# Both operations of each layer norm run half by half, where the first took all columns at once

## What was changed

The subtraction of the mean and the multiplication by the gain are moved into the loop over the halves. The order on VectorE was: first operation on 1024 columns, wait for `rstd`, second operation on half 0, second operation on half 1. It becomes: first operation on half 0, wait for `rstd`, second operation on half 0, first operation on half 1, second operation on half 1, with a `drain` ahead of each second operation.

```diff
-                v.scalar_tensor_tensor(out=x[:, t, :], in0=x[:, t, :], scalar=meanvar[:, t, 0:1],
-                                       in1=nm["place"][:, 0, :], op0=ALU.subtract, op1=ALU.mult)
                 scaled[0] += 1
-                dve.wait_ge(ln_rstd, scaled[0])
-                dve.drain()
                 for half in range(2):
                     h = slice(half * 512, (half + 1) * 512)
+                    v.scalar_tensor_tensor(out=x[:, t, h], in0=x[:, t, h], scalar=meanvar[:, t, 0:1],
+                                           in1=nm["place"][:, 0, h], op0=ALU.subtract, op1=ALU.mult)
+                    if half == 0:
+                        dve.wait_ge(ln_rstd, scaled[0])
+                    dve.drain()
                     ins = v.scalar_tensor_tensor(out=x[:, t, h], in0=x[:, t, h], scalar=rstd[:, t:t + 1],
                                                  in1=nm["place"][:, 1, h], op0=ALU.mult, op1=ALU.add)
                     if signal:
```

## The program it belongs to

```python
def layer_norm_2(x, g, b):
    xf = x.astype(jnp.float32)
    mu = jnp.mean(xf, -1, keepdims=True)
    var = jnp.mean(jnp.square(xf - mu), -1, keepdims=True)
    return ((xf - mu) * lax.rsqrt(var + LN_EPS) * g + b).astype(x.dtype)
...
        x = layer_norm_2(DEEPNORM_ALPHA * x + mix, ln1_g[l], ln1_b[l])
        xa = memory_cross_attn(x, memn, xa_wq[l], xa_wkv[l], xa_wo[l])
        x = layer_norm_2(DEEPNORM_ALPHA * x + xa, ln2_g[l], ln2_b[l])
        f = conv_ffn(x, ffn_w_up[l], ffn_conv_w[l], ffn_conv_b[l], ffn_w_down[l])
        x = layer_norm_2(DEEPNORM_ALPHA * x + f, ln3_g[l], ln3_b[l])
```

## Baseline

| what | before |
|---|---|
| median of three executions | 1555.14 us |
| span of the profiled execution | 1552.6 us |
| TensorE matmul busy | 1497.1 us (96%) |
| VectorE busy | 1062.8 us (68%) |
| ScalarE busy | 778.0 us (50%) |
| GpSimd busy | 123.2 us (8%) |
| share of the chain that ended last: TensorE, VectorE, ScalarE | 77%, 13%, 4% |
| line 1735 on that chain (VectorE, split of weights) | 5% |

### One profiled run, no edit

The page is one execution under the profiler, slowest core; times in us unless marked ns, Lnnn a source line. Parts: engine busy times, 40 slices in busy tenths (PEclk is TensorE's granted clock), DMA queues, the critical chain, the costliest instruction groups (busy, mean ns, idle before and its releaser), DMA issues.

```text
span 1552.6 us, 21682 instructions
## 1 busy us (share of the span) xinstructions
PE 1497.1 (96%) x8433; PEld 1264.8 (81%) x8433; DVE 1062.8 (68%) x1713; ACT 778.0 (50%) x1162; POOL 123.2 (8%) x98
## 2 busy tenths in 40 slices
PE   8999999999899999999999999999999999999997
PEld 5877888888677888878877988888788779888886
DVE  7777587667766787676345566878863555677777
ACT  4563544444554444434565344666545653446563
POOL 0130000000210000011022000000010320000000
PEclk9999999999999999999999999999999999999999
DMA  7534655656235655644614745556536147345551
GB/s 260 196 101 138 217 190 190 212 172 209 93 119 172 235 190 190 226 157 135 193 56 152 252 134 172 185 190 216 176 121 195 54 151 257 126 168 184 189 190 66
DMA packets 184429, 265.03 MB, mean 171 GB/s; under 512 B 7368, under 2 KB 139398, under 8 KB 184200
## 3 DMA queue, kind: packets, MB, share of 16 engines
q1 hardware_dynamic: 178712, 258.38, 50.2%
q10 hardware_dynamic: 5616, 5.26, 1.0%
HBM read 258.38 MB, written 5.24 MB: 170 GB/s over the span
## 4 chain that ended last, share of the span: by engine, by line
PE 77%; DVE 13%; ACT 4%; issue 3%; DVEq 2%; POOL 1%; ACTq 0%; POOLq 0%; DMA 0%; SPq 0%
PE psw L815 18%; PE psw L814 8%; PE psw L742 8%; PE psw L744 7%; PE psw L743 7%; DVE wlo L1735 5%; PE psa L742 4%; PE psa L744 4%; PE psa L743 4%; PE psa L876 3%; PE psa L874 3%; PE psa L926 2%; PE psw L898 2%; PE psa L943 1%; PE psw L818 1%
## 5 line engine op out<-in xcount | busy, mean ns | idle before, releaser
L1735 DVE TENSOR_TENSOR wlo<-raw,whi 128x2048 fp32r<-128x2048 f32 (+3 forms) x199 | 449.9, 2266 | 124.5 <-ACT whi L1347 124.1
L815 PE MATMUL psw<-xboth,whi 128*128 128x512 f32 x1344 | 464.7, 396 | 1.2 <-DVE wlo L1735 1.2
L1347 ACT ACTIVATE whi<-raw 128x2048 fp32r<-128x2048 f32 (+3 forms) x199 | 375.0, 1885 | 175.6 <-PE psw L744 91.3
L814 PE MATMUL psw<-xboth,wlo 128*128 128x256 f32 x1176 | 327.9, 279 | 0.0
L815 PEld LDWEIGHTS psw<-xboth,whi 128*128 128x128 f32 x1344 | 242.7, 188 | 49.1 <-DVE wlo L1735 2.3
L814 PEld LDWEIGHTS psw<-xboth,wlo 128*128 128x128 f32 x1176 | 221.7, 189 | 7.5
L742 PE MATMUL psw<-whi,xboth 128*128 128x512 f32 (+3 forms) x472 | 181.8, 385 | 6.4 <-DVE wlo L1735 5.3
L744 PE MATMUL psw<-whi,xboth 128*128 128x512 f32 (+3 forms) x472 | 178.8, 379 | 0.0
L743 PE MATMUL psw<-wlo,xboth 128*128 128x512 f32 (+3 forms) x472 | 178.6, 378 | 0.0
L1409 ACT ACTIVATE r<-psw 128x512 f32<-128x512 f32 x88 | 52.5, 596 | 174.7 <-PE psw L815 164.2
L742 PE MATMUL psa<-whi,rr 128*128 128x512 f32 x352 | 137.5, 391 | 1.4 <-DVE rr L2365 1.3
(11 more groups left out here) (290 smaller groups left out, 2209.9 us busy)
## 6 DMA issues: line engine op xcount, KB each, us to landing
raw<-in_w_gu SPq DMA_DIRECT2D x44, 1024.0 KB, 5.1
raw<-in_ffn_w_up SPq DMA_DIRECT2D x42, 1024.0 KB, 5.1
raw<-in_w_down SPq DMA_DIRECT2D x22, 1024.0 KB, 4.9
raw<-in_ffn_w_down SPq DMA_DIRECT2D x22, 1024.0 KB, 4.8
raw<-in_w_in SPq DMA_DIRECT2D x20, 1024.0 KB, 5.3
raw<-in_xa_wkv SPq DMA_DIRECT2D x16, 1024.0 KB, 5.4
raw<-in_w_o SPq DMA_DIRECT2D x8, 1024.0 KB, 5.2
raw<-in_w_out SPq DMA_DIRECT2D x8, 1024.0 KB, 5.2
```

What stands on the lines that cost most here:

```text
L814: pe.matmul(bank[:, 0:S], wl[:, k, cols], xhi[:, k, :], start=False, stop=False)
L815: ins = pe.matmul(bank.rearrange("p (i s) -> p i s", i=2), wh[:, k, cols], xboth[:, :, k, :], start=k == 0, stop=k == KD - 1)
L1347: nc.scalar.activation(tile_flat("hi", i), tile_flat("raw", i), ACT.Copy).then_inc(hi_ready, 1)
L1735: v.tensor_tensor(tile_flat("lo", i), tile_flat("raw", i), tile_flat("hi", i).bitcast(F32), ALU.subtract).then_inc(lo_ready, 1)
```

## Forecast, written ahead of the run

Around a norm VectorE's serial order was taken to set the pace, with rstd deciding when half 0's second operation starts. Some 14 exposed calls x 0.7 us = 10 us gave 1565 us, within 1556 to 1572 us.

## On the chip

The edit hardly moved the run time (+0.42%).

The kernel after the change took 1560.56 us (median of 6 executions, 1560.45 to 1560.80), the kernel before 1553.88 us beside it: a ratio of 1.0042, 95% interval 1.0023 to 1.0061. The change costs 6.7 us by the medians. Single executions of the kernel before are not all alike: in a later series of 30, ten took 1549.4 to 1550.1 us at a mean granted TensorE clock of 0.994 to 0.995, eighteen took 1554.4 to 1555.6 us at 0.991 to 0.993, and two took 1558.9 us at 0.991.

What follows compares the result with a forecast made beforehand.

Steps and rivals of the forecast that it cites:

- `rstd` ends the wait, and the half behind it is serial: VectorE in a norm: rstd sets the second operation's start on half 0; the moved half delays half 1 by 0.7 us.
- x_ready for half 0 comes no earlier: VectorE in a norm: after the first half it idles about 1.1 us, and half 0's second operation starts when it did before.
- Exposed calls: Norms on the chain through both halves: some 14 of 24 calls, an estimate, pay 0.7 us each; the others are covered.
- The sum: Whole kernel: 14 exposed calls x 0.7 us = 10 us, giving 1565 us.
- Size: Whole kernel: chance of slower by over 0.5% 0.62, within 0.5% 0.35, faster by over 0.5% 0.03.
- The way out that the prediction named: Queued TensorE work behind most norms; only the program's end and three or four norms pay, near 1558 us; within 0.5%: 0.35.

## Looking back

### Why the prediction was right in direction, and where its sum was wrong

**The main cause.** The change moves half of the norm's first operation from the time in which VectorE would idle for `rstd` to behind it, and the norm ends 0.29 us later on VectorE, 3.50 us after the first operation begins in place of 3.21 us. Calls with dependent VectorE or TensorE work right behind them pay that: at 134 us the kernel is 1.65 us behind the kernel before at one call and 1.94 us at the next. With the first operation still in two halves, but both put back ahead of the wait, the kernel took 1551.8 us against 1554.8 us of before (ratio 0.9994, 0.9981 to 1.0007), and not the 1560.5 us of the change; with the moved half pass left out it took 1551.3 us; with the change made only in the twelve calls that the traces showed to pay, it had the ratio of the whole change, 1.0042 (4.0 us more by the medians, 1558.8 us against 1554.8 us); and one more pass of 0.76 us behind the wait in those twelve, 9.1 us in all, added 9.7 us in the fastest execution, and 15.2 us by the medians.

**Right: `rstd` ends the wait, and the half behind it is serial.** The prediction said that the moved half, some 0.7 us, would stand between the two second operations. It does: from the start of the second operation on half 0 to that on half 1 it is 1.49 us after (1554.02 to 1555.51), and it was 0.67 us before, where the two took 1.42 us in all at 0.75 us each. The half pass and its drain put 0.82 us there.

**The step that failed: "x_ready for half 0 comes no earlier".** The prediction had VectorE idle for about 1.1 us after the shorter first operation, since it took GpSimd's power as a fixed 1.52 us. It is not: with the half-wide operation it takes 0.99 us, in both cases until some 0.4 us after VectorE's operation is over, and in the first norm of the program, where VectorE waits for the gain and runs nothing, 0.55 us. VectorE idles 0.52 us a call, as before, and half 0 starts at 1.26 in place of 1.79 us, 0.53 us earlier. So of the 0.82 us that the half pass and its drain put behind the wait, 0.53 us came back, and the price per call is 0.29 us and not 0.7 us. The trace of before had the hint: the power of the first norm stands there with 0.55 us among the others with 1.52 us.

In the Trainium skill, "SBUF — State Buffer", section "Who interferes with whom", a VectorE instruction with two SBUF inputs and a GpSimd instruction that reads SBUF contend for a shared interface, and the one that comes first holds it for its whole length. The three durations agree with that rule (0.55, 0.99 and 1.52 us under nothing, a 0.74 us and a 1.28 us operation with two inputs in SBUF that had begun 0.16 us ahead of the power), and the run with both halves ahead agrees too, where the power was over after 0.99 us with a second VectorE operation still running. That contention at this interface is the reason is not shown beyond these durations.

**Exposed calls.** The prediction counted 14 of 24 as paying, an estimate from the chain that ended last. With the change in twelve calls chosen by their lag in the two traces the ratio was 1.0042, and with the change in the other twelve 1.0015 (1.0000 to 1.0029): the count was about right, though two of the other twelve, at 24 and at 1362 us, stand on the chain after the change. Norms that TensorE's memory matmuls follow, such as the one at 849 us, are covered: its two calls added no lag (4.65 to 4.66 us).

**The sum.** 14 x 0.7 us gave 10 us; the direct cost is about 12 x 0.29 = 3.5 us, and 5.8 us (1560.53 against 1554.76 us) to 6.7 us was measured. That the sum came out only 3 to 4 us too high owes something to two errors against each other, and so to luck: the price was more than twice too high, and nothing was set down for what changes between the norms. The range from 1556 us would have held the 3.5 us alone, too. Between norms the trace shows this: behind the norm after the first mixer of block one the granted clock is 0.83 over 10 us in place of 1.00, and the kernel falls 1.62 us further behind there with no norm in between; at another place without a norm it makes up 0.94 us. Of the 6.1 us between the two profiled spans some 3.5 us are steps at norms, and 2.6 us the net of such rises and falls. More time at the low clock as a whole is not what they are, since the mean granted clock was 0.990 before and 0.991 after. How they divide between the covered calls and the places of half-clock stretches stays open; no run held the clock fixed.

**Size.** The greater chance was put on slower by over 0.5%. Measured were 0.42% (0.23 to 0.61) and, in a second series, 0.34% (0.21 to 0.47): clearly slower, but within half a per cent. With 0.29 us for 0.7 us in the same sum, 14 x 0.29 = 4.1 us, 0.26%, the forecast would have stood on that side. The way out that the prediction named, enough queued TensorE work behind most norms for a time near 1558 us, was half true: about half of the calls are covered.

### What to carry to other kernels

Splitting an operation in two can let the first consumer start earlier and still lose, when the split also moves work from under a wait to behind it: here half 0 was taken up 0.53 us earlier and the norm ended 0.29 us later. Fill the wait with all the work that does not need its result, then do what does. Before taking the duration of a short instruction on another engine as its own cost, look for one of the same kind in the trace with nothing beside it: here 0.55 us stood against 1.52 us. An earlier signal for one half is worth little where the end of the whole sets what follows: two kernels whose norms ended alike (2.86 and 2.89 us) took the same time to 0.5 us, though one took up half 0 0.22 us earlier.

### What the runs showed of the hardware that was not expected

GpSimd's power of 128 x 1 elements took 0.55, 0.99 or 1.52 us, by the VectorE operation that it ran beside: none, 512 columns (0.74 us) or 1024 columns (1.28 us), and it ended some 0.4 us after that operation. Between two back-to-back VectorE operations of 512 columns, which took 1.40 us together, it got through without a visible delay to either, so a VectorE operation cut in two lets a short GpSimd operation finish earlier.

TensorE's granted clock fell to 1.2 GHz in stretches that lie at different places in the two kernels: over 10 us behind the norm at 146 us it was 1.00 before and 0.83 after. More waiting for norms did not by itself go with a lower clock. The profile of the change had 14.3 us of TensorE's idle time in 20 such waits at a mean granted clock of 0.991, that of the kernel before 9.6 us in 12 at 0.990, and that with the change in the twelve covered calls alone 12.2 us in 21 at 0.994. Over the executions the kernel with the change stood at 0.989 to 0.992 in eleven, and with one more pass behind the wait in twelve calls at 0.985 to 0.988 in four. What makes the clock fall at one place and not at another was not tried.
